# Four durations in the time model that orders the work of three engines

## The diff under test

Four constants of the model change: the TensorE time of a step and of a scatter, the queue time of a row (the 1.38) and of a piece of w_up (the 1.34). The model's other durations, VectorE's `COST` among them, stay. The scatters woven into the earlier items, in the first loop of `pe_ops`, keep 0.95.

```diff
-                    yield ("step", (n, i), 1.72 if n in (0, DENSE) else 3.44)
+                    yield ("step", (n, i), 1.71 if n in (0, DENSE) else 3.42)
                     if i >= 32 and n + 1 < DENSE:
-                        yield ("scat", NBATCH * (n + 1) + i - 32, 0.95)
+                        yield ("scat", NBATCH * (n + 1) + i - 32, 0.88)
                 yield ("passed", n, 0.0)
...
                     self.pool += 1.24 if f[0] == "row" else 0.3
-                    self.ask(self.pool, 1.38, f, 3.0)
+                    self.ask(self.pool, 1.29, f, 3.0)
                     self.next_fetch += 1
...
                         if kind == "step":
-                            self.ask(self.pe, 1.34, ("piece", self.at), 2.2)
+                            self.ask(self.pe, 1.29, ("piece", self.at), 2.2)
```

## The program it belongs to

```python
def one_block(xb):                                   # 128 tokens
    q = (xb @ w_q).reshape(PEER_BLOCK, PEER_HEADS, 2, PEER_DK_HALF)
    s = jnp.einsum('thcd,hcnd->thcn', q, keys)
    sv, si = lax.top_k(s, PEER_TOPK)
    cand = sv[:, :, 0, :, None] + sv[:, :, 1, None, :]
    cv, ci = lax.top_k(cand.reshape(PEER_BLOCK, PEER_HEADS, PEER_TOPK * PEER_TOPK), PEER_TOPK)
    ...
    eid = i0 * PEER_N_KEYS + i1
    gate = jax.nn.softmax(cv, axis=-1)
    u = w_down[eid]
    act = jax.nn.gelu(jnp.einsum('td,thkd->thk', xb, u), approximate=False)
    return jnp.einsum('thk,thkd->td', gate * act, w_up[eid])
```

## The kernel as it stood

| what | value |
|---|---|
| median of 3 runs | 3307.62 us (3302.66 to 3312.67) |
| profiled execution | 3298.0 us, span 3296.2 us |
| TensorE busy | 3069.3 us, 93% |
| VectorE busy | 2489.9 us, 76% |
| ScalarE, GpSimd busy | 781.2 us, 1590.9 us |
| HBM read and written | 1076.4 MB, 327 GB/s over the span |
| dot: 1024 instructions | 1218 ns each, and 81 ns for the accumulator behind each |
| hot: 224 instructions | 1223 ns each |
| up: 127 instructions | 1287 ns each |
| chain that ended last | PE 61%, DMA 12%, DVE 10% |

### One profiled run, no edit

The page is one execution under the profiler, slowest core; times in us unless marked ns, Lnnn a source line. Parts: engine busy times, 40 slices in busy tenths (PEclk is TensorE's granted clock), DMA queues, the critical chain, the costliest instruction groups (busy, mean ns, idle before and its releaser), DMA issues.

```text
span 3296.2 us, 33182 instructions
## 1 busy us (share of the span) xinstructions
PE 3069.3 (93%) x11349; PEld 1812.3 (55%) x11349; DVE 2489.9 (76%) x5098; ACT 781.2 (24%) x2068; POOL 1590.9 (48%) x1269
## 2 busy tenths in 40 slices
PE   8999799978998997788999999999999999997977
PEld 5677688857855754453545545545545545543422
DVE  2298434987979799998997799898898857645553
ACT  2001632023402002441504303403403403400000
POOL 0000002645456567762566756757657746544431
PEclk9999899989998798899999999999999999998999
DMA  3111366989899999999999999999999999899997
GB/s 129 45 39 57 129 222 238 402 322 353 300 345 381 367 365 359 368 361 353 401 392 364 369 399 367 370 409 382 356 409 375 361 410 358 318 411 409 395 410 271
DMA packets 326172, 1077.17 MB, mean 327 GB/s; under 512 B 40468, under 2 KB 73877, under 8 KB 325340
## 3 DMA queue, kind: packets, MB, share of 16 engines
q0 software_dynamic: 172416, 625.03, 49.4%
q1 hardware_dynamic: 119275, 428.87, 34.7%
q10 hardware_dynamic: 34312, 21.16, 2.1%
HBM read 1052.50 MB, written 23.94 MB: 327 GB/s over the span
## 4 chain that ended last, share of the span: by engine, by line
PE 61%; DMA 12%; DVE 10%; POOL 2%; ACT 2%; issue 2%; ACTq 1%; SPq 0%; DVEq 0%; POOLq 0%
PE psum L1702 43%; DMA arena<-in_w_up 6%; PE psum L1505 5%; DVE arena L2064 5%; PE psum L1549 5%; DMA arena<-in_w_down,arena 3%; PE psum L1551 2%; POOL arena L1437 2%; PE psum L1678 2%; ACTq L2324 1%; DMA arena<-in_w_q 1%; ACT arena L2351 1%; DVE arena L2089 1%; DMA arena<-in_cache_mv 1%; ACT L2249 0%
## 5 line engine op out<-in xcount | busy, mean ns | idle before, releaser
L1437 POOL DMA_INDIRECT arena<-in_w_down,arena x1024 | 1377.6, 1345 | 839.7 <-DVE arena L2064 645.1
L1702 PE MATMUL psum<-arena 128*128 128x512 f32 x3584 | 1599.4, 597 | 70.5 <-DMA arena<-in_w_up 65.9
L2064 DVE CUSTOM_DVE_ANT_0 arena<-arena 128x1024 f32<-128x1024 f32 x1024 | 1224.6, 1218 | 188.3 <-DMA arena<-in_w_down,arena 183.6
L1702 PEld LDWEIGHTS psum<-arena 128*128 128x128 f32 x3584 | 663.2, 191 | 863.6 <-issue 729.4
L1549 PE MATMUL psum<-arena 128*128 128x256 f32 (+2 forms) x1536 | 358.7, 387 | 22.0 <-DVEq L1867 11.9
L2089 DVE TENSOR_TENSOR arena<-constants,arena 128x1024 f32<-128x1024 f32 x224 | 273.3, 1223 | 104.3 <-PE psum L1505 86.4
L2382 ACT ACTIVATE arena<-arena 128x128 f32<-128x128 f32 x896 | 285.7, 390 | 271.3 <-DVE arena L2089 271.2
L1549 PEld LDWEIGHTS psum<-arena 128*128 128x128 f32 x1536 | 266.3, 194 | 102.9 <-DVEq L1867 13.7
L1505 PEld LDWEIGHTS psum<-arena 128*128 128x128 f32 x1792 | 237.9, 194 | 125.8 <-issue 80.6
L1505 PE MATMUL psum<-arena 128*128 128x128 f32 x1792 | 242.3, 279 | 19.0 <-ACT arena L2382 12.3
L2165 DVE SCALAR_TENSOR_TENSOR psum<-arena,psum 128x1024 f32<-128x1024 f32 x127 | 163.4, 1287 | 117.3 <-DMA arena<-in_w_up,arena 117.1
(11 more groups left out here) (320 smaller groups left out, 2034.6 us busy)
## 6 DMA issues: line engine op xcount, KB each, us to landing
arena<-in_w_up SPq DMA_DIRECT2D x512, 512.0 KB, 6.9
arena<-in_w_gates SPq DMA_DIRECT2D x96, 768.0 KB, 6.7
arena<-in_w_o SPq DMA_DIRECT2D x40, 512.0 KB, 6.8
arena<-in_w_q SPq DMA_DIRECT2D x32, 512.0 KB, 6.6
arena<-in_w_down,arena POOLq DMA_INDIRECT x1024, 8.3
arena<-in_w_chunks SPq DMA_DIRECT2D x26, 512.0 KB, 3.4
arena<-scratch_s POOLq DMA_DIRECT2D x64, 128.0 KB, 7.6
scratch_s<-arena ACTq DMA_DIRECT2D x11, 512.0 KB, 8.6
```

The lines of the kernel that those rows point to most:

```text
L1437: pool.indirect_dma_start(dst, None, table, bass.IndirectOffsetOnAxis(ap=idN[:, n % 2, j:j + 1], axis=0)).then_inc(here, 16)
L1702: mm = pe.matmul(psum[:, 2 * (m % 2) + h, :], coef_block(m, s % NKEYS), wup[s % WUPR][:, h * 512:(h + 1) * 512], start=first, stop=end)
L2064: dve.tensor_tensor_reduce(row, row, rowD[slot_of["x", n]], 1.0, 0.0, ALU.mult, ALU.add, dots[:, n % 3, j:j + 1]).then_inc(row_used, 1)
```

## Measured

Run time went up by 0.57%.

The changed kernel takes 3324.93 us (median of 6 runs, 3315.84 to 3328.5) against 3305.33 us for the kernel before on the same chips: ratio 1.0057, 95% interval 1.0045 to 1.007. It is slower by 19.6 us. The profiled execution has a span of 3324.1 us, 27.9 us above that of before, whose profiled execution, 3298.0 us, was one of its quickest. Every engine runs as many instructions as before, and TensorE's order is the same to the last instruction, so the two traces can be laid side by side at TensorE's.

A forecast was written before the change was run, and what follows sets the result against it. It took TensorE as the bound from about 1650 to 2900 us and full queues in the tail; 26 us gained there less 10 us charged before 1500 us gave 16 us gained, 3292 us, range 3255 to 3332.

The forecast's parts named there:

- The charge ahead of the passes: Before 1500 us, rows land later than the new constants say and VectorE stands with gate work behind: 10 us lost.
- Rows pulled forward in the passes: In the five passes, one-hots come later among the dots: up to 40 rows pulled forward, 20 counted, 26 us of queue time.
- That this pays 26 us in the tail: In the tail, where rows and pieces share full queues, the rows pulled forward end the kernel at most 26 us earlier.
- The way to the other side: Attention and woven stretch: VectorE waits for rows, TensorE starts passes 25 us later, never regains it, 3333 us; slower 0.30.

## Looking back

### Why the prediction was wrong

**The main cause.** The change is slower by 19.6 us because the new duration of a row (the gather of one tile of w_down), 1.29 for 1.38 us, makes an order that brings TensorE later to its passes through w_up. The model sees rows early and puts more dots (VectorE's reductions of the rows) ahead of the evacuations of the gate products, which TensorE waits for. With this duration for the first 400 rows alone, and all else as before, the kernel took 3327.63 us against 3304.6 us. TensorE stands until the last of these evacuations (L1860), which starts at 1284.55 us before and at 1318.02 us after, 33.5 us later. The whole core and VectorE's dots alone from 560 us to there (each dot counts as two instructions, the reduction and the reading of its accumulator), before:

```profile
560.00:1284.60 724.60, 646.52 (x2821) 472.61 (x2819) 628.08 (x1577) 146.81 (x298) 422.23 (x350) 0.94 0.95 355
560.00:1284.60 724.60, 372.64 (x624) 0.94 0.95 355
```

and after:

```profile
560.00:1318.10 758.10, 655.55 (x2831) 477.97 (x2830) 641.52 (x1584) 144.40 (x296) 444.86 (x366) 0.92 0.94 351
560.00:1318.10 758.10, 394.03 (x660) 0.92 0.94 351
```

That is 312 dots before and 330 after, 18 more. Other work of VectorE moved behind the evacuation, so VectorE is busy for 13.4 us longer, 641.52 for 628.08 us. A dot costs less than its 1.22 us and the 0.08 us of the reading together, since the next dot starts while they end; the kernel before:

```profile
1272.86 1.22 DVE L2064 CUSTOM_DVE_ANT_0 arena<-arena 128x1024 f32<-128x1024 f32 x1
1274.01 0.08 DVE L2064 DVE_READ_ACCUMULATOR2_ANT arena<- 128x1 f32 x1
1274.01 1.22 DVE L2064 CUSTOM_DVE_ANT_0 arena<-arena 128x1024 f32<-128x1024 f32 x1
```

The dots are 1.15 us apart, which is the model's own duration of a dot. The rest of the 33.5 us is waits. VectorE's in the same two stretches; before:

```profile
DVE arena L2064 <- DMA arena<-in_w_down,arena: 40.1, 35, 14.6
DVE arena L1864 <- ACT arena L2249: 34.1, 6, 21.5
```

after:

```profile
DVE arena L2064 <- DMA arena<-in_w_down,arena: 50.0, 41, 13.8
DVE arena L1864 <- ACT arena L2249: 39.9, 6, 24.5
DVE constants L2049 <- ACT constants L2369: 8.3, 1, 8.3
```

The waits for rows grow by 9.9 us, those for ScalarE by 5.8 us at one place, and one of 8.3 us is new. The other executions agree: with the old order ahead of the passes three more traces show 40.6 to 44.7 us of waits for rows and none at L2049, and the run with the new duration for the first 400 rows alone shows 53.2 and 6.5 us. TensorE's own waits for VectorE's evacuations (L1857, L1860 and the queue at L1867), from 560 to 1500 us, were 34.8 us before:

```profile
PE psum L1565 <- DVE constants L1860: 16.5, 1, 16.5
...
PE psum L1549 <- DVEq L1867: 10.6, 3, 5.9
PE psum L1549 <- DVE arena L1857: 7.7, 4, 2.3
```

and are 57.0 us after:

```profile
PE psum L1565 <- DVE constants L1860: 20.5, 1, 20.5
PE psum L1549 <- DVEq L1867: 20.3, 4, 6.8
PE psum L1549 <- DVE arena L1857: 13.2, 6, 7.2
...
PE psum L1565 <- DVE arena L1860: 3.0, 1, 3.0
```

TensorE is also busy for 10.1 us longer with the same instructions up to the first step of the passes (1315.33 and 1325.44 us, at a mean granted clock of 0.95 and 0.94).

**The charge ahead of the passes** was put at 10 us, for rows that land later than the constants say. The delay at the first step measured 30.4 us between the two profiled executions, and 22 to 30 us counting the scatter of the first step. The sign was right. The waits for rows were about that size, 9.9 us between the two executions and 5 to 13 us over all of them. The charge left out what else the order does in VectorE's queue: 13.4 us more work ahead of the last evacuation, and, between the two executions, 12.1 us more waits for ScalarE (the 5.8 and 8.3 us, and 2.0 us less at L1857). With the early dots cut to half their length the new order was 16.4 us late instead of 30.4.

**Rows pulled forward in the passes**, forecast at 20 of some 40, was right as a mechanism: VectorE's waits for TensorE ahead of the one-hots (which it builds for the matrix of coefficients) fell from 86.4 to 15.1 us and the queues rose from 382 to 389 GB/s between 2400 and 2650 us.

**That this pays 26 us in the tail** is the step that failed. The forecast followed the rows to the end of the passes and not through the program order of VectorE: the first up (L2163, the first row of w_up that VectorE sums for the last block) stands behind dot 40 of the last block and needs the last turn of TensorE (the last block of coefficients, in the same PSUM banks). VectorE waited there 93.9 us, and the rows in hand were given back: near the end of TensorE's work on the coefficients GpSimd had issued 1013 row fetches, for 1005 before. The wait was visible before the change, 16.3 us long, and so the limit to any gain. The Trainium skill ("PSUM — Partial Sum Buffer", section "Engine vs sequencer instructions") says that the queues of ScalarE, VectorE and GpSimd are strictly first in, first out; the trace agrees, with VectorE idle for 93.87 us although a dot, which needs nothing from the turn, stood next behind the first up. With the old order ahead of the passes, the new durations behind it and the first up 24 dots later, the kernel took 3278.54 us, 26 us under before: the forecast size, but only with an edit that the change does not hold, and the agreement is in part luck. Against the old durations with the first up at the same place, 3303.02 us, it had 29 more rows fetched, not 20, and gained 24.5 us, some 0.8 us a row (an estimate from these numbers) and not 1.3. With the old order ahead of the passes and the first up left in place it took 3305.2 us against 3304.6 us.

**The way to the other side** was named: VectorE waits for rows, the passes start 25 us later and nothing is regained, 3333 us. Passes that start 30.4 us later and 3324.93 us are what was measured, but the waits for rows are only about a third of it. The chance of 0.30 for slower was too low, since the gain it was weighed against had no way to the end.

### What to carry to other kernels

A duration that a planner's model takes from one stage need not hold in another. A row is 512 KB: at 1.29 us the model lets the queues move 406 GB/s, and ahead of the passes they moved 355 and 351 GB/s at a DMA share of 0.95 and 0.94, some 1.5 us for 512 KB (estimates from the bytes and these rates). So, by these rates, the cheaper row makes the model put in dots ahead of work that the bounding engine waits for, while their rows come later than it says. That a duration for each stage makes a better plan there was not run. Whoever forecasts that work moves forward should follow it through the in-order queue to the next fixed wait, and read how long that wait is already. To find which part of a plan made the loss, split the change at a point in the order and compare when the bounding engine passes it.

### What the runs showed of the hardware

A DMA share of 1.00 was not the end of what the queues can move: from 1900 to 2400 us the kernel before shows shares of 0.98 and 1.00 at 380 and 383 GB/s, and the run with the new durations in the passes and the first up 24 dots later shows 1.02 and 1.00 at 400 and 393 GB/s, with TensorE busy for 250.00 and 249.70 us of each 250 us.
